# One decoder layer: recurrence set between projection runs of eight, a bias lookup over 1168 positions, packed constants, first pages issued by three queues

### What is the reference?

```python
def compress(rows, w1, b1, w2, b2):            # paged cache rows -> compressed keys and values
    ...
    h = b1
    for r in range(CMP_RATIO):
        h = h + jnp.einsum('bngf,fe->bnge', ch[:, r:r + n_cmp], w1[r])
    return jnp.einsum('bnge,ed->bngd', jax.nn.silu(h), w2) + b2

def nsa_core(...):                              # three branches: compressed, selected, window
    s = jnp.einsum('btgpd,bcgd->bgptc', q, kc) * scale
    s = s + tbl[t5_bucket(dist_c)].transpose(2, 3, 0, 1)
    p_cmp = masked_softmax(s, dist_c >= 0)
    ...                                         # selected: top-k blocks, bias tbl[t5_bucket(dist_s)]
    s = s + tbl[t5_bucket(dist_w)].transpose(2, 3, 0, 1)
    p_win = masked_softmax(s, (dist_w >= 0) & (dist_w < WINDOW) & (wpos[None, :] >= 0))
    ...

def hgrn2_chunked(q, k, v, log_f, s0):
    def step(S, inp):
        qc, kc, vc, lc = inp
        b = jnp.cumsum(lc, axis=2)
        o = jnp.einsum('bhtd,bhde->bhte', qc * jnp.exp(b), S)
        diff = b[:, :, :, None, :] - b[:, :, None, :, :]
        dec = jnp.exp(jnp.where(causal[:, :, None], diff, -jnp.inf))
        a = jnp.einsum('bhtd,bhsd,bhtsd->bhts', qc, kc, dec)
        o = o + jnp.einsum('bhts,bhse->bhte', a, vc)
        b_last = b[:, :, -1]
        S = jnp.exp(b_last)[..., None] * S + jnp.einsum(
            'bhsd,bhse->bhde', kc * jnp.exp(b_last[:, :, None] - b), vc)
        return S, o
    s_T, o = lax.scan(step, ...)

def mixer_out(o_att, o_hg, og, attn_gain, hg_gain, w_out, dtype):
    ...
    return jnp.concatenate([a, h], axis=-1) @ w_out

yp = swiglu_half(yp, ...)                       # first feed-forward, prompt and sample rows alike
mp, ... = prompt_mixer(rms_norm(yp, norm_mix), ...); ms, ... = sample_mixer(...)
yp = swiglu_half(yp + mp, ...)                  # second feed-forward
```

### Which lines change?

- The bias lookup has 1168 columns (3 pieces) instead of 6320. The compressed, window and sample biases, formerly columns of their own, are read out of these by VectorE with reversed or strided copies, and a mask is added; the small transfers of the compressed-branch bias, and two of three per head of the sample bias, are gone.
- The small constants come in 6 transfers instead of 20, packed by partition on the host.
- The 16 pages of the first unit are issued by three queues (6 SyncE, 5 ScalarE, 5 GpSimd); the first-layer weights come in parts of 2 and 6 column groups instead of 4 and 4.
- The projection between the recurrence's pieces is cut into runs of 8 matmuls and dealt over the beats by `RUNS`. The product of the masked scores and the values has 128 rows instead of 64, the other half holding zeros, and follows the product of state and queries, where it alternated with it head by head. The masked scores have two buffers.

```diff
...
 LF = 1168
-LW = 544
-C_WIN = LF
-C_CS = C_WIN + LW
-C_CP = C_CS + TS * 64
-C_ALL = C_CP + TP * 16
+NSB = 1032
 NKS = 1616
 RAW = 4
 SLOTS = 4
 N_OUT = 2 * KT
-N_SMALL = 20
-NB_ROWS = -(-C_ALL // 512)
+N_SMALL = 6
+NB_ROWS = -(-LF // 512)
...
-        am = at("am", 14.125, [P, HG, 64])
+        am_ = [at(f"am{k}", off, [P, HG, 64]) for k, off in enumerate((14.125, 74))]
...
-        def first_layer(v, half):
-            return (w1raw[:, 4 * half:4 * half + 4].rearrange("p j r e -> p (j r e)"),
-                    io["w_first"][v, :, 2048 * half:2048 * half + 2048])
+        def first_layer(v, part):
+            j = slice(0, 2) if part == 0 else slice(2, 8)
+            return (w1raw[:, j].rearrange("p j r e -> p (j r e)"), io["w_first"][v, :, 512 * j.start:512 * j.stop])
+
+        SP_PAGES, ACT_PAGES, POOL_PAGES = 6, 5, 5
+
+        def load_page(eng, u, k, landed=None):
+            v, i = u // 4, u % 4
+            page = eng.value_load(ptab[0:1, 16 * i + k:16 * i + k + 1], min_val=0, max_val=cache_cmp.shape[0] - 1)
+            eng.dma_start(pages[u % 2][:, k].rearrange("p g j c -> p (g j c)"),
+                          cache_cmp[bass.ds(page, 1), v].rearrange("n p e -> (n p) e")
+                          ).then_inc(s[landed or f"rows_ld{u % 2}"], 16)
 
         def sync_cached(sp):
             def unit(u):
-                v, i = u // 4, u % 4
-                for k in range(16):
-                    page = sp.value_load(ptab[0:1, 16 * i + k:16 * i + k + 1], min_val=0, max_val=cache_cmp.shape[0] - 1)
+                for k in range(SP_PAGES if u == 0 else 16):
                     if k == 0 and u >= 2:
                         sp.wait_ge(s["c_lo"], 8 * (u - 1))
-                    sp.dma_start(pages[u % 2][:, k].rearrange("p g j c -> p (g j c)"),
-                                 cache_cmp[bass.ds(page, 1), v].rearrange("n p e -> (n p) e")
-                                 ).then_inc(s[f"rows_ld{u % 2}"], 16)
+                    load_page(sp, u, k)
...
                 dve.wait_ge(s[f"tb_ld{g % 2}"], 16 * (g // 2 + 1))
+                for j, x in enumerate((96, 224)):
+                    link(dve.tensor_copy(cpb[:, j, 4 * g:4 * g + 4, 0:x // 16 + 1], tb_[:, g % 2, :, x::-16]))
...
-        OUT_AT = {**{b: b for b in range(11)}, 12: 11, 14: 12, 17: 13, 18: 14, 19: 15}
-        BEAT_OF = {i: b for b, i in OUT_AT.items()}
         BEATS = 20
+        RUNS = [(1, 1), (1, 2)] * 4 + [(1, 2), (0, 1)] + [(1, 1)] * 8 + [(0, 4), (0, 4)]
+        FIRST_RUN = [sum(sum(r) for r in RUNS[:b]) for b in range(BEATS + 1)]
+        OUT_AT = {b: -(-FIRST_RUN[b] // 3) for b in range(BEATS) if -(-FIRST_RUN[b] // 3) * 3 < FIRST_RUN[b + 1]}
...
-                link(dve.tensor_copy(bb[:, 0:1032], bbr[:, 1031::-1]))
-                link(dve.tensor_copy(bb[:, 1032:1552], bbr[:, 1551:1031:-1]))
-                link(dve.tensor_copy(bb[:, 1552:1616], bbr[:, 1552:1616]))
+                link(dve.tensor_copy(bb[:, 0:NSB], bbr[:, NSB - 1::-1]))
+                link(dve.tensor_copy(bb[:, 1032:1552], bbr[:, 519::-1]))
+                link(dve.tensor_tensor(bb[:, 1032:1032 + TS], bb[:, 1032:1032 + TS], wmask[:, :], ALU.add))
+                link(dve.tensor_copy(bb[:, 1552:1615], bbr[:, 1000::-16]))
+                link(dve.memset(bb[:, 1615:1616], NEG))
...
+        def pe_out_run(pe, i, run):
+            w, xs = ((ohi, xh), (ohi, xl), (olo, xh))[run]
+            if run == 0:
+                pe.wait_ge(s["o_hi"], i + 1)
+                if i >= 2:
+                    pe.wait_ge(s["o_ev"], i - 1)
+            if run == 2:
+                pe.wait_ge(s["o_lo"], i + 1)
+            for k in range(8):
+                x = 8 * (i // KT) + k
+                if i % KT == 0 and run < 2:
+                    pe.wait_ge(s["x_hi" if run == 0 else "x_lo"], x + 1)
+                c = slice(k * P, (k + 1) * P)
+                mm = pe.matmul(bank[i % 2][:, 0:T], w[:, i % 2, c], xs[:, x, :], start=run == 0 and k == 0,
+                               stop=run == 2 and k == 7)
+            if run == 2:
+                mm.then_inc(s["o_done"], 1)
+
+        def pe_out_runs(pe, b, part):
+            first = FIRST_RUN[b] + sum(RUNS[b][:part])
+            for r in range(first, first + RUNS[b][part]):
+                pe_out_run(pe, r // 3, r % 3)
+
+
...
+        def pe_hgrn_scores(pe, c, ks):
             a = bank[2]
-            if c:
+            if c and ks[0] == 0:
                 pe.wait_ge(s["h_am"], 4 * c)
-            for k in range(parts(c)):
+            for k in ks:
...
+            o = lambda h: bank[5][:, h * 64:(h + 1) * 64]
+            if c:
+                for h in range(HG):
+                    pe.matmul(o(h), st[:, h, :], qi_[:, c % 2, h, :], start=h == 0, stop=False, skip_group_check=True)
             for h in range(HG):
-                o = bank[5][:, h * 64:(h + 1) * 64]
-                mm = pe.matmul(o, vt[r, i, h * P:(h + 1) * P], am[r, h, :], start=True, stop=c == 0)
-                if c:
-                    mm = pe.matmul(o, st[:, h, :], qi_[:, c % 2, h, :], start=False, stop=True)
+                mm = pe.matmul(o(h), vt[:, i, h * P:(h + 1) * P], am_[c % 2][:, h, :], start=c == 0 and h == 0,
+                               stop=h == HG - 1, skip_group_check=True)
             mm.then_inc(s["h_op"], 1)
             if c == 0:
...
-        def pe_head(pe, h):
-            wait_state(pe, h)
-            if h == 0:
-                pe.wait_ge(s["h_o"], 4)
-                pe.wait_ge(s["h_am"], 17)
-                pe.wait_ge(s["h_kst"], 10)
-            if h >= 2:
-                pe.wait_ge(s["h_oe"], h - 1)
+        def pe_head(pe, h, quad):
+            if quad == 0:
+                wait_state(pe, h)
+                if h == 0:
+                    pe.wait_ge(s["h_zero"], 1)
+                    pe.wait_ge(s["h_o"], 4)
+                    pe.wait_ge(s["h_am"], 17)
+                    pe.wait_ge(s["h_kst"], 10)
+                if h >= 2:
+                    pe.wait_ge(s["h_oe"], h - 1)
             o = head_bank(h)
-            pe.matmul(o, vt[0:64, 2, h * P:(h + 1) * P], am[0:64, h, :], start=True, stop=False, skip_group_check=True)
-            for b in range(NB):
+            if quad == 0:
+                pe.matmul(o, vt[:, 2, h * P:(h + 1) * P], am_[0][:, h, :], start=True, stop=False, skip_group_check=True)
+            for b in range(4 * quad, 4 * quad + 4):
                 mm = pe.matmul(o[:, TS * b:TS * b + TS], s0[h % SLOTS][:, b, :], qi_[:, 0, h, TS * b:TS * b + TS],
                                start=False, stop=b == NB - 1, skip_group_check=True)
-            mm.then_inc(s["h_so"], 1)
+            if quad:
+                mm.then_inc(s["h_so"], 1)
+
+        def pe_head_state(pe, h):
...
-                if b < 2 * (NC + 1):
+                c, h = b // 2, b - 2 * (NC + 1)
+                if h < 0:
                     if b % 2 == 0:
-                        pe_hgrn_scores(pe, b // 2)
-                    elif b // 2 < NC:
-                        pe_hgrn_results(pe, b // 2)
-                elif b - 10 < HG:
-                    pe_head(pe, b - 10)
-                if b >= 12:
-                    pe_head_sum(pe, b - 12)
-                if b in OUT_AT:
-                    pe_out(pe, OUT_AT[b])
+                        pe_hgrn_scores(pe, c, range(0, 2) if c < NC else range(1))
+                    pe_out_runs(pe, b, 0)
+                    if b % 2 == 0:
+                        if c < NC:
+                            pe_hgrn_scores(pe, c, range(2, 4))
+                        pe_hgrn_keys(pe, c)
+                    elif c < NC:
+                        pe_hgrn_results(pe, c)
+                elif h < HG:
+                    pe_head(pe, h, 0)
+                    pe_out_runs(pe, b, 0)
+                    pe_head(pe, h, 1)
+                    pe_head_state(pe, h)
+                if h >= 2:
+                    pe_head_sum(pe, h - 2)
+                pe_out_runs(pe, b, 1)
             for i in range(KT, N_OUT):
-                pe_out(pe, i)
+                for run in range(3):
+                    pe_out_run(pe, i, run)
...
+            pool.wait_ge(s["s_pv"], NB + 1)
+            pool.wait_ge(s["seg_set"], 3)
+            pool.memset(vt[64:P, 2, :], 0.0).then_inc(s["h_zero"], 1)
...
+            act.dma_start(table[0:32, :], io["rel_bias_table"]).then_inc(s["ld_table"], 16)
             act.dma_start(onehot[:, :], io["c_onehot"]).then_inc(s["ld_table"], 16)
-            act.dma_start(table[0:32, :], io["rel_bias_table"]).then_inc(s["ld_table"], 16)
-            for half in range(2):
-                act.dma_start(*first_layer(0, half)).then_inc(s[f"w1_ld{half}"], 16)
+            act.dma_start(*first_layer(0, 0)).then_inc(s["w1_ld0"], 16)
+            act.wait_ge(s["ld_pt"], 16)
+            for k in range(SP_PAGES, SP_PAGES + ACT_PAGES):
+                load_page(act, 0, k)
+            act.dma_start(*first_layer(0, 1)).then_inc(s["w1_ld1"], 16)
```

(97 more changed lines are left out.)

35 lines of the change are left out of this document (14 added, 21 removed).

### What does the profiler show before the change?

The page is one execution under the profiler, slowest core; times in us unless marked ns, Lnnn a source line. Parts: engine busy times, 40 slices in busy tenths (PEclk is TensorE's granted clock), DMA queues, the critical chain, the costliest instruction groups (busy, mean ns, idle before and its releaser), DMA issues.

```text
span 2905.3 us, 47966 instructions
## 1 busy us (share of the span) xinstructions
PE 2863.4 (99%) x19432; PEld 2730.3 (94%) x19432; DVE 1475.8 (51%) x1852; ACT 1005.9 (35%) x1150; POOL 96.9 (3%) x169
## 2 busy tenths in 40 slices
PE   8999999999999999999999989999999999999999
PEld 5789999999999999998888879899999999999999
DVE  4434444434444444446667777585444434444433
ACT  3433334223223233333332253344333223223222
POOL 2110000000000011100000000010000000000000
PEclk9999999999999999998999998789999999999999
DMA  8364455455455454533336761436555455455454
GB/s 217 100 205 131 145 153 154 138 150 170 145 150 153 127 163 149 209 133 116 119 110 212 230 204 54 123 117 188 146 154 147 130 149 171 145 152 151 128 149 136
DMA packets 637326, 437.54 MB, mean 151 GB/s; under 512 B 20109, under 2 KB 621901, under 8 KB 629661
## 3 DMA queue, kind: packets, MB, share of 16 engines
q1 hardware_dynamic: 634210, 419.13, 47.9%
q0 software_dynamic: 2608, 13.71, 1.5%
q10 hardware_dynamic: 380, 2.93, 0.3%
HBM read 422.33 MB, written 21.65 MB: 153 GB/s over the span
## 4 chain that ended last, share of the span: by engine, by line
PE 94%; DVE 3%; ACT 2%; issue 1%; SPq 1%; DMA 0%; ACTq 0%; POOLq 0%; POOL 0%; DVEq 0%
PE bank L419 64%; PE bank L766 11%; PE bank L1769 4%; PE bank L690 2%; PE bank L692 2%; PE bank L691 2%; ACT whi L745 1%; PE bank L2225 1%; PE bank L1928 1%; PE bank L1390 1%; PE bank L1180 1%; PE bank L485 0%; PE bank L1938 0%; DVE wlo L750 0%; PE bank L1336 0%
## 5 line engine op out<-in xcount | busy, mean ns | idle before, releaser
L324 DVE TENSOR_TENSOR wlo<-wraw,whi 128x2048 fp32r<-128x2048 f32 (+1 forms) x305 | 612.6, 2008 | 509.2 <-ACT whi L320 485.8
L320 ACT ACTIVATE whi<-wraw 128x2048 fp32r<-128x2048 f32 (+1 forms) x305 | 513.1, 1682 | 679.5 <-PE bank L419 679.5
L419 PE MATMUL bank<-xl,whi 128*128 128x320 f32 x2816 | 441.8, 309 | 0.0
L419 PE MATMUL bank<-xh,whi 128*128 128x320 f32 x2816 | 441.8, 309 | 0.0
L419 PE MATMUL bank<-xh,wlo 128*128 128x320 f32 x2816 | 441.6, 309 | 0.0
L419 PEld LDWEIGHTS bank<-xl,whi 128*128 128x128 f32 x2816 | 420.2, 188 | 0.2
L419 PEld LDWEIGHTS bank<-xh,whi 128*128 128x128 f32 x2816 | 420.1, 188 | 0.1
L419 PEld LDWEIGHTS bank<-xh,wlo 128*128 128x128 f32 x2816 | 420.2, 188 | 0.0
L419 PE MATMUL bank<-hl,whi 128*128 128x320 f32 x1408 | 227.3, 309 | 0.0
L419 PE MATMUL bank<-hh,whi 128*128 128x320 f32 x1408 | 227.3, 309 | 0.0
L419 PE MATMUL bank<-hh,wlo 128*128 128x320 f32 x1408 | 227.3, 309 | 0.0
(11 more groups left out here) (338 smaller groups left out, 2810.0 us busy)
## 6 DMA issues: line engine op xcount, KB each, us to landing
wraw<-in_w_ffn_gate_up SPq DMA_DIRECT2D x176, 1024.0 KB, 5.4
wraw<-in_w_ffn_down SPq DMA_DIRECT2D x128, 704.0 KB, 4.5
wraw<-in_w_mix SPq DMA_DIRECT2D x52, 1024.0 KB, 5.0
pages<-in_cache_cmp SPq DMA_DIRECT2D x128, 128.0 KB, 2.0
oraw<-in_w_mix_out SPq DMA_DIRECT2D x32, 512.0 KB, 3.5
k_sel<-in_slc_k SPq DMA_DIRECT2D x64, 128.0 KB, 2.5
s_v<-in_slc_v SPq DMA_DIRECT2D x64, 128.0 KB
o_win_sample<-in_state_win_kv POOLq DMA_DIRECT2D x8, 1008.0 KB, 15.0
```

The source lines that it names most:

```text
L320: act.activation(whi[:, a % 2, 0:size], wraw[:, a % RAW, 0:size], ACT.Copy).then_inc(s["hi_ready"], 1)
L324: dve.tensor_tensor(wlo[:, a % 2, 0:size], wraw[:, a % RAW, 0:size], whi[:, a % 2, 0:size].bitcast(F32), ALU.subtract).then_inc(s["lo_read ...
L419: mm = pe.matmul(b, w[:, a % 2, c], x[:, kk, :], start=first, stop=end)
```

### How fast was the old version?

| | us |
|---|---|
| median of 3 runs | 2903.29 (2899.12 to 2904.34) |
| the profiled execution | 2907.07, span 2905.3 |
| TensorE (PE) matmul busy in the span | 2863.4 (99%) |
| VectorE (DVE) busy | 1475.8 (51%) |
| ScalarE (ACT) busy | 1005.9 (35%) |
| mean granted TensorE clock | 0.981 |

### Faster or slower?

The kernel now needs 1.1% less time.

The changed kernel takes 2872.16 us (median of 4 runs, 2870.17 to 2872.99), against 2903.65 us before (4 runs, 2899.12 to 2904.34): a ratio of 0.9894, 95% interval 0.9877 to 0.9911. In medians 31.5 us are gone; between the two profiled executions, whose spans are 2905.3 and 2868.5 us, it is 36.8 us. Differences between traces are to be read with that much room.

A forecast was written before the change was run, and what follows sets the result against it. The prediction took TensorE to bound the kernel nearly everywhere, with time lost only where its work starts late or runs at the lower clock. Sum: 2903 - 9 (start) - 13 (recurrence) = 2881 us, range 2866 to 2893.

The forecast's parts named there:

- its largest term: Recurrence, about 1749 to 1915 us: a third of about 40 us of low-clock time won back, 13 us.
- two places: The start, 9 us gained, and the recurrence, 13 us: where TensorE's work starts late or runs at the lower clock.
- the sign: Whole kernel: faster by over 0.2% at 0.93, within 0.2% at 0.04, slower by over 0.2% at 0.03.
- The start: Before the first cache matmul: shorter lookup, then transfers bound; matmul near 19 us, 12 us earlier, 9 us gained net.
- 3 of its 12 us back: At the start: second weight part shares queues with the next unit's pages, costing 3 us of the lead.
- The recurrence: About 1749 to 1915 us: runs of eight and the 128-row scores' product win back 13 us of low-clock time.
- that share: Recurrence: a third, 13 us, of the about 40 us put down to the clock.
- a chunk's results still stand in one piece: Recurrence chunks: given as a reason why not all of the clock's about 40 us comes back.
- where it was most sceptical: Head beats: VectorE itself busy 9.43 of 10 us, so not all the clock's time would be won back.
- some 7.3 us a head: Head beats of the recurrence: VectorE's time per head beat by its instructions, limiting the gain.
- its strongest way to a slower kernel: Recurrence: shorter runs leave TensorE waiting for VectorE, clock low; 15 us lost against 9 gained, 2909 us; slower 0.03.
- What counted as nothing: Removed small transfers and constants: nothing on TensorE waits for them, so they count as nothing.

### Why the total was near and its largest term too small

**The total.** 2881 us was predicted, with 2866 to 2893 as the range; the kernel takes 2872.2 us, against 2903.65 us before. The prediction's two places were the right ones, the sign was right, and the saving was too small by 9 us, nearly all of it in the recurrence.

**The start: right in time, in part by luck.** The prediction said that the one-hot lookup (20.67 us on TensorE) would shrink out of the way, that the transfers would then bound, and that the first cache matmul would come near 19 us. The lookup took 4.07 us and was over at 8.2 us, the DMA engines were 95% busy from 2 to 18 us, and the matmul came at 19.89 us, where it was at 31.36 us. But two sizes in the transfer time were off and cancelled: the prediction took 2.8 MB at 198 GB/s, and the core moved 5.1 MB at 317 GB/s in these 16 us. Issuing also limits, which the prediction left out. With all sixteen pages on one queue, at 1.1 us a page, the first matmul came at 23.5 us, so the three queues are worth some 3 to 4 us. Of the other 7.8 us, 4.0 us are pages that landed sooner and 3.8 us the lookup that no longer ended behind them.

The prediction gave 3 of its 12 us back for the second part of the first-layer weights. The lead was 11.75 us at the first unit's second layer. At the recurrence it was 12.5 us in the changed kernel and 9.3 to 10.9 us in four kernels with the same start and the same work up to there, so between nothing and some 2.5 us were given back. With the recurrence's products and placement put back and the start and the lookup changed, the kernel took 2893.1 us against 2903.2 us: 10 us, where 9 us were forecast.

**The recurrence: right stage, too small, its two causes not parted.** The prediction read that the clock was low there, took this to cost some 40 us, and gave a third of it, 13 us, to runs of eight large matmuls between the small ones together with the scores' product at 128 rows. The failing step is that share: it was guessed as a fraction of the clock's time, not worked out per product, and it did not say which of the two would bring it; that a change of row count costs time at full clock too stood in no term. The time from the first chunk's results to the projection behind the last head went from 163.9 us to 138.5 us in the traces, 25.4 us less; in medians the recurrence brought 21.5 us.

**The main cause of the measured outcome is the product of masked scores and values at 128 rows instead of 64.** With that product at 128 rows and the projection put back in whole half tiles where it stood before, the kernel took 2871.6 us, as much as the whole change (2872.2 us). With the product put back to 64 rows and head-by-head alternation as well it took 2893.1 us, and with the alternation kept but the rows at 128 it took 2870.7 us. So about 21.5 of the 31.5 us come from the 128 rows. Two things are in it:

- *The alternation of 64-row and 128-row matmuls.* Before, each head's 64-row product was followed by a 128-row one, and a pair took 0.73 us at full clock. At 128 rows, still alternating, it took 0.44 us; at 64 rows, but grouped, the 32 records of a chunk took 3.66 to 3.76 us, and at 128 rows 3.52 us. A change of rows so costs about 0.14 us, (0.73 - 0.44) / 2. The same 0.14 us stands between 3.66 and 3.52 us, where one change is the difference, and between 1.98 and 1.84 us for the new state's 64-row matmuls behind 128-row or behind 64-row products. The Trainium skill, "TensorEngine Tiling (Array Packing)", Key Properties, says that changing the tiling mode drains TensorE; a cost at each change agrees with it, though the traces do not show what TensorE does in the 0.14 us. Order alone is not the cause: 128 rows alternating took 2870.7 us, grouped 2871.6 us.
- *The clock after 64-row work.* Alternating at 64 rows, the granted clock went from 0.98 to 0.50 within a chunk's results, with TensorE never idle, and it stayed there for the new state (3.7 us instead of 2.0) and into the projection (5 to 6 us for a half tile instead of 3.7). Grouped at 64 rows it still fell, somewhat later. At 128 rows with whole half tiles it stood at 1.00 through all four chunks, although the new state's product, 2.0 us a chunk, has 64 rows in every kernel.

The chunks took 71.6 us with 64 rows alternating, 59.7 us with 64 rows grouped, and 53.4 us with 128 rows. Sixteen changes a chunk in three chunks are an estimated 7 us of these 18 us (24 pairs at 0.29 us); the other 11 us are then, as an estimate, the clock. The heads took 89.4, 94.4 and 86.7 us in the same kernels. Their own small product changed its rows along with the chunks', and no run parts the two.

The prediction named as a reason for taking only a third that "a chunk's results still stand in one piece". That was wrong too: the same piece, at 128 rows, ran at full clock.

**The runs of eight: at 128 rows they moved time and won none.** They did what the prediction asked of them where it was most sceptical, in the head beats: the clock there, which had sunk to 0.50 in places, stood at 1.00 for the first 40 us, and VectorE, predicted to take some 7.3 us a head, bounds (9.90 of 10 us busy; five heads from 1824.36 to 1860.92 us, 7.3 us each). From the projection behind the fourth chunk's results to that behind the last head it took 76.9 us, with three runs more in it, where whole half tiles took 86.7 us: with a run at 1.17 us that is 13 us won. The chunks before took 61.6 us, with three runs fewer, against 53.4 us: 12 us lost. The loss is visible: TensorE, with fewer large matmuls ahead of it, reached the third chunk's results before VectorE and ScalarE were ready (the last to come was ScalarE's copy of the keys, done at 1772.0 us), it stood idle for 3.6 us, and the work behind ran at half clock: 3.65 + 3.41 + 3.71 + 4.56 us for what takes 1.73 + 1.79 + 1.98 + 2.54 us one chunk later, 7.3 us more. That is the very course that the prediction named as its strongest way to a slower kernel, and it happened in one chunk. With the same runs all placed at the end of their beats it happened more often, and the kernel took 2903.0 us: such waits can take the whole gain of the 128 rows away. That the 13 us won and the 12 us lost cancel is luck; the prediction gave neither sum. Without the 128 rows the runs of eight gave 2887.3 us as median of ten executions from 2884.5 to 2917.6 us, against 2893.1 us for whole half tiles; why some of its executions fall over 2900 us was not settled.

**What counted as nothing: not shown.** The prediction took the dropped small transfers and the packed constants as worth nothing, since nothing on TensorE waits for them. No run puts them back. They lie within the smaller traffic around the first pages, which landed 4.0 us sooner, and a share of that may be theirs; the smaller one-hot matrix and the smaller first part of the weights are in it as well. The saving in medians, 31.5 us, is 10 us for the start with all that belongs to it and 21.5 us for the product's rows.

### What carries over to other kernels?

Where small float32 products with 64 rows stand among products with 128, fill them up with zeros to 128 rows: the matmul took no longer here (2.00 us for sixteen records of either kind), sixteen changes of row count a chunk fell away, and the clock held as long as TensorE did not wait. Price a low clock product by product, by what the same group takes at full and at half clock in the trace, before giving a share of it to one part of a change. And when large matmuls are dealt out to keep the clock up, look for the beat in which the other engines need the time: a wait of 3.6 us cost another 7 us at half clock behind it.

### What did the runs show of the hardware that was not expected?

- The granted clock fell to 1.2 GHz while TensorE was busy without a gap, in 64-row products of 64 columns: from 0.98 to 0.50 between 1757 and 1761 us of the kernel with 64-row and 128-row products alternating. The same products at 128 rows, half of them zeros, kept 2.4 GHz. The Trainium skill, "TensorE: Matmul & The Clock Gate", What's actually happening, says that the gate goes by how busy the array has been. These runs agree in so far as the work with fewer rows lost the clock; that rows filled with zeros hold it is their own finding, and what exactly is counted they do not show. The 64-row matmuls of the new state, 2.0 us between 128-row work, kept 1.00 where the products were at 128 rows and the projection in whole half tiles.
- A change between 64-row and 128-row float32 matmuls costs about 0.14 us at full clock, with no wait on another engine between them: a pair took 0.73 us with two changes and 0.44 us with none.
- SyncE needs 1.1 us to issue a page whose address it first reads from a table; sixteen in a row are 18 us, and the DMA engines were 42% busy meanwhile (14 to 16 us), against 95% with three queues issuing (2 to 18 us).
